# One Trainium2 block: attention's norm applied per token behind the output projection, two loads and two tables moved

## The chip, the cores and the metric

The kernel runs on one core of one Trainium2 chip. The metric is the device time of one execution in microseconds (us). Three runs of the kernel before took 1714.18, 1715.59 and 1716.85 us, median 1715.59. TensorE (PE in the profile) does matrix products and transposes, VectorE (DVE), ScalarE (ACT) and GpSimd (POOL) work on elements, SyncE (SP) issues most DMAs. TensorE has two clock levels, 1.2 and 2.4 GHz; the profile gives the granted clock as a share of the higher.

## The reference

One transformer block over 1024 tokens of width 1024, in float32. Its mixer is three mixers side by side, and what matters here is the join of attention's three dilated patterns, the norm of attention's 512 channels, and the output projection:

```python
    # dilated_attention: three patterns, weighted by their softmax sums
    w = jax.nn.softmax(jnp.stack(lses), axis=0)
    return jnp.sum(w[..., None] * jnp.stack(outs), axis=0)

    # the block
    y_a = rms_norm(y_a.reshape(B, S, ATTN_WIDTH).astype(x.dtype), attn_out_norm[l])
    x = x + jnp.concatenate([y_m, y_s, y_a], axis=-1) @ w_out[l]
    x = x + memory_cross_attention(rms_norm(x, norm_xattn[l]), rms_norm(mem, norm_mem[l]),
                                   xattn_w_q[l], xattn_w_kv[l], xattn_w_o[l])

    # rms_norm
    y = xf * lax.rsqrt(jnp.mean(xf * xf, axis=-1, keepdims=True) + RMS_EPS)
    return (y * gain.astype(f32)).astype(x.dtype)
```

The norm's factor is one number for each token, its gain one number for each channel.

## The kernel before, in words

The program is a row of stages with a barrier of all engines between them: input projection, mLSTM and S5 mixers (`mlstm_and_s5`), `attention`, `join_patterns`, the first `output_projection`, memory projections, memory attention, the second `output_projection`, router, 32 experts, combine. Each engine runs its own list in the order in which the code is written, and waits on semaphores. The mixers' output lies in `yT` with channels on partitions, as 8 blocks of 128 channels by 1024 tokens; blocks 4 to 7 are attention's.

`attention` works through 96 units (3 patterns, 8 tiles of 128 queries, 4 pairs of heads). For a unit TensorE makes two score products (L1532), VectorE adds the bias and takes the row maximum in one instruction (L1509, one operand in PSUM, one in SBUF), ScalarE takes the exponential (L1486), TensorE turns the result (L1544), VectorE copies it out of PSUM (L1517) and TensorE multiplies it by the values (L1561). SyncE loads at the stage's start the first pattern's bias (L1453, 1 MB), the first pattern's values (L1454, 2 MB), the rest of the bias, and more.

`join_patterns` weights and adds the three patterns. A first chain on VectorE (L1659 to L1674) makes the factors per token and head; TensorE turns them; GpSimd meanwhile builds a selecting table of zeros and ones (L1606, L1611), which ScalarE rounds (L1633). Then for 24 shares (2 halves of the tokens, 4 pairs, 3 patterns) TensorE spreads the factors over the channels (L1719) and VectorE multiplies (L1688). GpSimd adds the patterns, except the last addition of the second half, which is VectorE's (L1692). After that comes attention's norm: ScalarE squares (L1644), TensorE sums the squares over channels with a matrix of ones, so that every partition holds the sum (L1710), ScalarE takes the root over 128x512 elements (L1647), VectorE takes its reciprocal over as many (L1679) and scales by it and by the gain (L1681). This is done for each half of the tokens; the second half's is the last work of the stage.

`output_projection` rounds each operand into a high and a low part (ScalarE rounds, VectorE subtracts: L1783, L1816 for token tiles, L1795, L1822 for the weights), and for each of 8 token tiles makes two groups of 24 products (L96 to L98), one for each half of the output channels, in four PSUM banks in turn. VectorE adds each group to the residual (L1837), a norm follows (L1806 to L1849), and TensorE turns the scaled tile (L1861) one tile later. In the first of the two projections the norm of the 256 memory tokens (`Norm`: L139 to L180, its transposes L204) is put in between: ScalarE and VectorE do it ahead of tile 0's additions, TensorE behind the third group.

## Time and profile before

| | us |
|---|---|
| median of three runs | 1715.59 |
| the profiled execution | 1718.4 |
| its span in the profile | 1716.4 |
| TensorE busy | 1479.4 (86% of the span) |
| VectorE busy | 1095.3 (64%) |
| ScalarE busy | 796.1 (46%) |
| GpSimd busy | 170.6 (10%) |
| mean granted clock of TensorE | 0.933 |

A time inside the profile is counted from the span's start. Busy is the time in which an engine had an instruction in work; register, branch, semaphore and DMA-issuing instructions do not count. Attention runs from 368.1 to 520.8 us, the join to 573.8, the first output projection to 681.7. In a row of the timeline the bracket says how long the engine sat idle ahead of the instruction and what ended that.

### The profile page before, as it was taken

To read this page: it belongs to the slowest core of one execution; us is meant where nothing else is said; L and a number is where in the kernel's file an instruction comes from. 1 tells how busy PE (TensorE), PEld (TensorE's weight loads), DVE (VectorE), ACT (ScalarE), POOL (GpSimd) and SP (SyncE) were. 2 spreads that over 40 slices of the span, in tenths; PEclk is the share of its full clock that TensorE was granted. 3 is DMA by queue.
4 is the path that set the end of the run, shared out by engine and by line. 5 is a ranking of instruction groups with operands and counts; after the bars stand their busy time and mean duration, and the time that the engine had idled before them with its cause. 6 is when DMAs were issued, how large, how long until landed. Compare 5 with 4: busy or idle time off the path is not lost. (4 is left out here: it accounts for less than half of the span.)

```text
span 1716.4 us, 22902 instructions
## 1 busy us (share of the span) xinstructions
PE 1479.4 (86%) x8562; PEld 1208.9 (70%) x8562; DVE 1095.3 (64%) x1708; ACT 796.1 (46%) x1241; POOL 170.6 (10%) x125
## 2 busy tenths in 40 slices
PE   4988996959994798999989955999999999999950
PEld 3878885947672587988888814788778777877840
DVE  4315638768666643621464325988988988888847
ACT  4110004347782332511352212777777777777722
POOL 0000001100004000000000000111211211211103
PEclk9999999969996799999999975999999999999985
DMA  5112002133100230510700132999999999999937
GB/s 192 50 62 86 1 0 45 42 141 123 46 5 4 87 110 25 172 49 1 276 31 37 49 118 99 396 395 397 400 397 397 400 398 396 400 398 397 400 119 295
DMA packets 136319, 319.15 MB, mean 186 GB/s; under 512 B 8808, under 2 KB 27048, under 8 KB 135840
## 3 DMA queue, kind: packets, MB, share of 16 engines
q1 hardware_dynamic: 128496, 290.22, 45.2%
q0 software_dynamic: 7744, 27.86, 4.6%
q8 instruction: 52, 0.85, 0.2%
q14 instruction: 27, 0.22, 0.0%
HBM read 281.62 MB, written 35.85 MB: 185 GB/s over the span
## 5 line engine op out<-in xcount | busy, mean ns | idle before, releaser
L2556 DVE TENSOR_TENSOR gate_low<-raw_gate,gate_high 128x2048 fp32r<-128x2048 f32 x64 | 143.8, 2288 | 39.1 <-ACT gate_high L2515 39.1
L2556 DVE TENSOR_TENSOR down_low<-yT,down_high 128x2048 fp32r<-128x2048 f32 x64 | 143.8, 2288 | 32.5 <-ACT down_high L2515 32.5
L2515 ACT ACTIVATE down_high<-yT 128x2048 fp32r<-128x2048 f32 x64 | 119.1, 1909 | 82.8 <-DMA yT<-in_expert_w_down 82.8
L2515 ACT ACTIVATE gate_high<-raw_gate 128x2048 fp32r<-128x2048 f32 x64 | 119.0, 1908 | 73.1 <-DMA raw_gate<-in_expert_w_gu 42.4
L2556 DVE TENSOR_TENSOR up_low<-raw_up,up_high 128x2048 fp32r<-128x2048 f32 x64 | 143.4, 2281 | 1.2 <-ACT up_high L2515 1.1
L2515 ACT ACTIVATE up_high<-raw_up 128x2048 fp32r<-128x2048 f32 x64 | 119.0, 1908 | 22.6 <-DMA raw_up<-in_expert_w_gu 22.6
L96 PE MATMUL gate_bank<-gate_high,block_high 128*128 128x512 f32 x256 | 104.7, 409 | 14.6 <-DVE block_low L2562 14.6
L96 PE MATMUL down_bank<-down_high,hidden_high 128*128 128x512 f32 x256 | 103.2, 403 | 7.8 <-DVE down_low L2556 7.8
L1486 ACT ACTIVATE probs<-scores,attn_ends 128x128 f32<-128x128 f32 (+1 forms) x192 | 84.0, 439 | 41.0 <-DVE attn_ends L1509 41.0
L96 PE MATMUL up_bank<-up_high,block_high 128*128 128x512 f32 x256 | 103.0, 402 | 0.0
L98 PE MATMUL gate_bank<-gate_high,block_low 128*128 128x512 f32 x256 | 101.3, 396 | 0.0
L97 PE MATMUL gate_bank<-gate_low,block_high 128*128 128x512 f32 x256 | 101.3, 396 | 0.0
L98 PE MATMUL down_bank<-down_high,hidden_low 128*128 128x512 f32 x256 | 100.9, 394 | 0.0
L97 PE MATMUL down_bank<-down_low,hidden_high 128*128 128x512 f32 x256 | 100.9, 394 | 0.0
L98 PE MATMUL up_bank<-up_high,block_low 128*128 128x512 f32 x256 | 100.3, 392 | 0.0
L97 PE MATMUL up_bank<-up_low,block_high 128*128 128x512 f32 x256 | 99.6, 389 | 0.0
L2502 POOL COPY block_index<-indices 128x1 uint32 (+1 forms) x32 | 49.3, 1539 | 475.2 <-PE turn_bank L2664 419.2
L96 PE MATMUL gemm<-mix_xn_high,mix_w_high 128*128 128x512 f32 x224 | 89.9, 401 | 5.2 <-DVE mix_xn_low L180 3.1
L98 PE MATMUL gemm<-mix_xn_high,mix_w_low 128*128 128x512 f32 x224 | 89.4, 399 | 0.0
L97 PE MATMUL gemm<-mix_xn_low,mix_w_high 128*128 128x512 f32 x224 | 89.3, 399 | 0.0
L1509 DVE CUSTOM_DVE_ANT_0 scores<-as,attn_bias 128x128 f32<-128x128 f32 (+1 forms) x192 | 58.0, 349 | 45.0 <-PE as L1532 35.7
L1532 PE MATMUL as<-kT,qT 64*128 64x128 f32 (+1 forms) x384 | 68.4, 485 | 8.8 <-DVE attn_ends L1509 5.7
(438 smaller groups left out, 3561.0 us busy)
## 6 DMA issues: line engine op xcount, KB each, us to landing
raw_gate<-in_expert_w_gu SPq DMA_DIRECT2D x32, 2048.0 KB, 11.8
raw_up<-in_expert_w_gu SPq DMA_DIRECT2D x32, 2048.0 KB, 11.0
yT<-in_expert_w_down SPq DMA_DIRECT2D x32, 2048.0 KB, 11.8
y_dram<-yT SPq DMA_DIRECT2D x32, 512.0 KB, 11.3
y_dram<-y_zero SPq DMA_DIRECT2D x1, 8192.0 KB, 34.1
mix_chunks<-in_w_in SPq DMA_DIRECT2D x3, 2048.0 KB, 7.9
mixers_ring<-v_dram SPq DMA_DIRECT2D x3, 2048.0 KB, 11.1
mix_out_weights<-in_xattn_w_kv SPq DMA_DIRECT2D x6, 1024.0 KB, 5.7
```

Source lines behind the costliest of these rows:

```text
L96: pe.matmul(out, left_high, right_high, start=start, stop=False)
L97: pe.matmul(out, left_high, right_low, start=False, stop=False)
L98: return pe.matmul(out, left_low, right_high, start=False, stop=stop)
L1486: act.activation(pr[:, i % RING, q, 0:w], sx[:, i % RING, q, 0:w], ACT.Exp, scale=-1.0, bias=k.ends[:, n, h:h + 1], accum_out=k.ends[:, n, ...
L1509: dve.tensor_tensor_reduce(sx[:, i % RING, q, 0:w], sb[i % 2][q][:, 0:w], bias_of(p, t, h), -1.0, -NEG, ALU.add, ALU.min, k.ends[:, n, h:h ...
L1532: last = pe.matmul(sb[i % 2][q][:, 0:width(p, t)], columns(k.qT, p, t, j, q, False), columns(k.kT, p, t, j, q, True), start=True, stop=True)
L2502: pool.tensor_copy(index[:, :], k.indices[:, bass.ds(e, 1)]).then_inc(index_set, 1)
L2515: act.activation(half_of(k.parts[part][0], half).bitcast(F32R), half_of(k.raw[part], half), ACT.Copy)\
L2556: dve.tensor_tensor(half_of(k.parts[part][1], half).bitcast(F32R), half_of(k.raw[part], half), half_of(k.parts[part][0], half), ALU.subtra ...
```

## The change

Attention's output goes into the output projection without its norm. The gain of each channel is multiplied into rows 512 to 1023 of the projection's weights while they are rounded. The products of each output half are made in two groups: channels 0 to 511, which are added to the residual as before, and channels 512 to 1023, which are multiplied by a factor per token while they are added. That factor is made in the projection: GpSimd squares a token tile's attention channels, TensorE sums them over channels by four products with a column of ones, ScalarE takes the root and VectorE the reciprocal of 128x1 elements. The memory's norm moves behind tile 0 on ScalarE and VectorE, and behind the sixth group on TensorE; a PSUM bank goes to the sums, so the transposes have three banks in place of four. The join loses its norm, and its second-half sum goes to `yT`. GpSimd builds the selecting table and clears the factor pieces at the start of `attention`. The first pattern's bias is loaded in the mixers' stage into `yT`, behind the S5 outputs' products, and the values of the first two tiles are a load of their own.

```diff
+        yield 60
+        sp.wait_ge(sem["y_done"], 4)
+        sp.dma_start(k.first_bias, k.w["attn_bias"][:, :, 0:2 * BLK]).then_inc(sem["first_bias"], 16)
+        yield 95
+        sp.wait_ge(sem["first_bias"], 16)
...
-                first = slice(0, 2 * BLK)
-                sp.dma_start(bias[:, :, first], k.w["attn_bias"][:, :, first]).then_inc(bias_in[0], 16)
-                sp.dma_start(v[0], k.v_dram.rearrange("(t i) n -> i t n", i=P)).then_inc(v_in[0], 16)
-                rest = slice(2 * BLK, 5 * BLK)
-                sp.dma_start(bias[:, :, rest], k.w["attn_bias"][:, :, rest]).then_inc(bias_in[1], 16)
+                first_v = k.v_dram.rearrange("(t i) n -> i t n", i=P)
+                sp.dma_start(v[0][:, 0:2, :], first_v[:, 0:2, :]).then_inc(first_v_in, 16)
+                sp.dma_start(v[0][:, 2:, :], first_v[:, 2:, :]).then_inc(v_in[0], 16)
+                sp.dma_start(bias[:, :, :], k.w["attn_bias"][:, :, 2 * BLK:5 * BLK]).then_inc(bias_in, 16)
...
+                pool.memset(k.factor_pieces[:, :, :, :], 0.0)
+                pool.memset(k.join_select[:, :, :], 1.0).then_inc(select_made, 1)
+                for n, way in enumerate((1, -1)):
+                    pool.wait_ge(select_made, 2 * n + 1)
+                    for part in range(2):
+                        by_head = k.join_select[32 * part:32 * part + 32, :, :].rearrange("k i (q c) -> k i q c", q=2)
+                        pool.affine_select(out=by_head, in_=by_head, compare_op=ALU.is_ge, fill=0.0, base=0,
+                                           pattern=[[-2 * way, 3 * PAIRS], [-way, 2], [0, DH]], channel_multiplier=way)\
+                            .then_inc(select_made, 1)
...
-                dve.wait_ge(bias_in[0], 16)
...
+                    if m == 0:
+                        pe.wait_ge(first_v_in, 16)
+                    if m == 2 * PAIRS or (p and m % per_pattern == 0):
...
-                        act.activation(half(squares, j, h), half(y, j, h), ACT.Square).then_inc(squared, 1)
...
-                def finish(h):
-
-                    dve.wait_ge(root, h + 1)
-                    step(dve.reciprocal(inverse[:, h, :], inverse[:, h, :]))
-                    for j in range(PAIRS):
-                        step(dve.scalar_tensor_tensor(out=half(k.heads[2], j, h), in0=half(y, j, h),
-                                                      scalar=k.vec[:, gain0 + j:gain0 + j + 1], in1=inverse[:, h, :],
-                                                      op0=ALU.mult, op1=ALU.mult))
...
+                        step(dve.tensor_tensor(mine, half(k.heads[0], j, h), mine, ALU.add))
...
-                        last = pe.matmul(qb[h][:, :], ones[:, :], half(squares, j, h), start=(j == 0), stop=(j == PAIRS - 1))
...
+        parts = ((0, 4), (4, KT)) if first else ((0, KT),)
+        groups = [(h, c0, c1) for h in range(2) for c0, c1 in parts]
+        N = len(groups)
...
+                    for t in range(TT):
+                        if t:
+                            pool.wait_ge(summed, t)
+                        mine = tokens(t)[:, 4:KT, :]
+                        pool.tensor_tensor(squares[:, :, :], mine, mine, ALU.mult).then_inc(multiplied, 1)
...
+                def attn_norm(t):
+                    act.wait_ge(summed, t + 1)
+                    act.activation(attn_stat[:, t, 0:1], sums[:, t:t + 1], ACT.Sqrt, scale=1.0 / A_W, bias=eps[:, 0:1])\
+                        .then_inc(attn_root, 1)
...
+                        scale = k.vec[:, gain_of(c):gain_of(c) + 1] if first and c >= 4 else 1.0
+                        act.activation(w[0][:, h, c, :].bitcast(F32R), k.chunk(chunks[h], HALF)[:, c, :], ACT.Copy, scale=scale)\
...
                 round_tile(1)
                 if first:
-                    mem_norm.scalar(act)
+                    act.wait_ge(filled, 2)
+                    attn_norm(0)
                 for t in range(TT):
                     if 1 <= t < TT - 1:
                         round_tile(t + 1)
+                    if first and t < TT - 1:
+                        attn_norm(t + 1)
                     if t >= 2:
                         place(t - 2)
-                    act.wait_ge(added, 2 * t + 2)
+                    act.wait_ge(added, N * (t + 1))
...
+                    if first and t == 0:
+                        mem_norm.scalar(act)
...
+                        source = k.chunk(chunks[h], HALF)[:, c, :]
+                        if first and c >= 4:
+                            dve.scalar_tensor_tensor(out=w[1][:, h, c, :].bitcast(F32R), in0=source,
+                                                     scalar=k.vec[:, gain_of(c):gain_of(c) + 1], in1=w[0][:, h, c, :],
+                                                     op0=ALU.mult, op1=ALU.subtract).then_inc(w_low, 1)
...
+                        dve.wait_ge(attn_root, t + 1)
+                        dve.reciprocal(attn_stat[:, t, 1:2], attn_stat[:, t, 0:1]).then_inc(attn_inverse, 1)
+                        dve.wait_ge(attn_inverse, t + 1)
...
+                        if first and c0 == 4:
+                            dve.wait_ge(added, g)
+                            dve.scalar_tensor_tensor(out=part, in0=bank[g % 4][:, :], scalar=attn_stat[:, t, 1:2], in1=part,
+                                                     op0=ALU.mult, op1=ALU.add).then_inc(added, 1)
...
+                def sum_squares(t):
+                    pe.wait_ge(multiplied, t + 1)
+                    if t:
+                        pe.wait_ge(attn_root, t)
+                    for c in range(PAIRS):
+                        last = pe.matmul(sums[:, t:t + 1], squares[:, c, :], ones[:, 0:1], start=(c == 0),
+                                         stop=(c == PAIRS - 1))
+                    last.then_inc(summed, 1)
+
+                if first:
+                    pe.wait_ge(filled, 2)
+                    sum_squares(0)
...
+                    for n, (h, c0, c1) in enumerate(groups):
+                        g = N * t + n
                         if g >= 4:
                             pe.wait_ge(added, g - 3)
-                        for c in range(KT):
+                        if first and g == 7:
+                            mem_norm.wait_all(pe)
+                        for c in range(c0, c1):
                             if t == 0:
                                 pe.wait_ge(w_low, KT * h + c + 1)
                             last = split_product(pe, bank[g % 4][:, :], [part[:, t % 2, c, :] for part in tile],
-                                                 [part[:, h, c, :] for part in w], c == 0, c == KT - 1)
+                                                 [part[:, h, c, :] for part in w], c == c0, c == c1 - 1)
                         last.then_inc(product, 1)
-                        if first and g == 2:
+                        if first and g == 5:
+                            pe.wait_ge(added, 4)
                             mem_norm.tensor(pe)
-                    if first and t == 1:
-                        mem_norm.wait_all(pe)
+                        if first and n == 0 and t < TT - 1:
+                            sum_squares(t + 1)
```

TensorE at the border of the join and the first projection, before (jq: the norm's sums over a half of the tokens; mix_out_p: the projection's products):

```order
L1710 MATMUL jq<-mixers_ring,join_ones 128x512 x4
L1598 UNCONDITIONAL_BRANCH
L1852 UNCONDITIONAL_BRANCH
L96 MATMUL mix_out_p<-mix_out_whigh,mix_out_thigh 128x512
L97 MATMUL mix_out_p<-mix_out_wlow,mix_out_thigh 128x512
L98 MATMUL mix_out_p<-mix_out_whigh,mix_out_tlow 128x512
```

The same place now, the stage's first rows and then the place behind tile 0's first group of twelve products:

```order
L1610 UNCONDITIONAL_BRANCH
L1862 UNCONDITIONAL_BRANCH
L1881 MATMUL attn_sums<-sum_ones,attn_squares 128x1 x4
L96 MATMUL mix_out_p<-mix_out_whigh,mix_out_thigh 128x512
L97 MATMUL mix_out_p<-mix_out_wlow,mix_out_thigh 128x512
L98 MATMUL mix_out_p<-mix_out_whigh,mix_out_tlow 128x512
```

```order
L98 MATMUL mix_out_p<-mix_out_whigh,mix_out_tlow 128x512
L1881 MATMUL attn_sums<-sum_ones,attn_squares 128x1 x4
L96 MATMUL mix_out_p<-mix_out_whigh,mix_out_thigh 128x512
L97 MATMUL mix_out_p<-mix_out_wlow,mix_out_thigh 128x512
L98 MATMUL mix_out_p<-mix_out_whigh,mix_out_tlow 128x512
```

The norm's four wide products have gone from the join; a set of four products of one column (attn_sums) stands ahead of tile 0, and the next tile's set stands behind the first of tile 0's four groups.

ScalarE in the projection, from the rounding of the weights on, before (mix_out_whigh: the weights' high part; mem_stat and memory_high: the memory's norm; L1806 and L1808: tile 0's norm):

```order
L1795 ACTIVATE mix_out_whigh<-mix_out_weights 128x512 x16
L1783 ACTIVATE mix_out_thigh<-yT 128x1024
L139 ACTIVATE x_residual,mem_stat<-x_residual 128x1024 x2
L144 ACTIVATE mem_stat<-mem_stat 128x1 x2
L149 ACTIVATE memory_high<-mix_out_turn 128x4x128 x4
L1806 ACTIVATE yT,mix_out_stat<-x_residual 128x8x128
L1808 ACTIVATE mix_out_stat<-mix_out_stat 128x1
```

Now, from the rounding of token tile 1 on:

```order
L1773 ACTIVATE mix_out_thigh<-yT 128x1024
L1767 ACT_TABLE_LOAD
L1767 ACTIVATE attn_norm_stat<-attn_sums,sum_eps 128x1 x2
L1800 ACTIVATE yT,mix_out_stat<-x_residual 128x8x128
L1802 ACTIVATE mix_out_stat<-mix_out_stat 128x1
L139 ACTIVATE x_residual,mem_stat<-x_residual 128x1024 x2
L144 ACTIVATE mem_stat<-mem_stat 128x1 x2
L149 ACTIVATE memory_high<-mix_out_turn 128x4x128 x3
```

The roots of attention's sums (attn_norm_stat) and a table load stand behind the rounding of the second token tile, and the memory's norm stands behind tile 0's.

VectorE at the end of the join, before (jf: the spread factors; L1692: the last addition of a pair):

```order
L1692 TENSOR_TENSOR mixers_ring<-mixers_ring,yT 128x512
L1688 TENSOR_TENSOR mixers_ring<-mixers_ring,jf 128x512 x2
L1688 TENSOR_TENSOR yT<-yT,jf 128x512
L1692 TENSOR_TENSOR mixers_ring<-mixers_ring,yT 128x512
L1679 RECIPROCAL join_inverse<-join_inverse 128x512
L1681 SCALAR_TENSOR_TENSOR yT<-mixers_ring,vec,join_inverse 128x512 x4
```

Now:

```order
L1664 TENSOR_TENSOR yT<-yT,jf 128x512
L1668 TENSOR_TENSOR yT<-mixers_ring,yT 128x512
L1664 TENSOR_TENSOR mixers_ring<-mixers_ring,jf 128x512 x2
L1664 TENSOR_TENSOR yT<-yT,jf 128x512
L1668 TENSOR_TENSOR yT<-mixers_ring,yT 128x512
L1610 UNCONDITIONAL_BRANCH
```

The reciprocal and the scaling at the end are gone, and the addition writes to yT.

## Rows read from the trace of the kernel before

**Rows 1.** Windows: length, busy us (count) by engine, PE clock, DMA share, GB/s.

```profile
520.80:573.80 53.00, 25.77 (x48) 11.41 (x48) 36.65 (x48) 10.39 (x15) 23.71 (x20) 0.63 0.00 0
533.00:540.00 7.00, 7.00 (x14) 3.32 (x12) 7.00 (x13) 1.20 (x2) 5.66 (x5) 0.50 0.00 0
```

**Rows 2.** Timeline, attention's start: start, us, instruction, [idle before <-releaser].

```profile
374.52 0.29 DVE L1509 CUSTOM_DVE_ANT_0 scores<-as,attn_bias 128x128 f32<-128x128 f32 x1 [7.49 <-DMA attn_bias<-in_attn_bias]
368.20 1.23 PE L1532 MATMUL as<-kT,qT 64*128 64x128 f32 x8 [3.16 <-PEq L2869]
368.16 1.28 ACT L1486 ACT_TABLE_LOAD   x1 [8.91 <-PEq L2869]
374.85 0.40 ACT L1486 ACTIVATE probs<-scores,attn_ends 128x128 f32<-128x128 f32 x1 [5.41 <-DVE attn_ends L1509]
380.34 0.94 PE L1561 MATMUL ob<-probsT,mixers_ring 128*64 128x128 f32 x8
```

**Rows 3.** Timeline, first chain of the join, DVE and POOL.

```profile
522.18 0.36 DVE L1664 TENSOR_TENSOR join_parts<-join_factors,attn_ends 128x192 f32<-128x192 f32 x1 [0.43 <-ACT join_factors L1631]
523.68 1.10 DVE L1668 TENSOR_TENSOR join_factors<-join_factors,join_low 128x192 f32<-128x192 f32 x1
524.82 1.60 DVE L1672 CAST factor_pieces<-join_factors 128x192 fp32r<-128x192 f32 x1
526.45 1.77 DVE L1674 TENSOR_TENSOR factor_pieces<-join_factors,factor_pieces 128x192 fp32r<-128x192 f32 x1
522.92 6.82 POOL L1611 TENSOR_SCALAR_AFFINE_SELECT join_select<-join_select 32x1536 f32<-32x1536 f32 x4
```

**Rows 4.** Timeline, first share of the join, ACT and DVE.

```profile
529.77 1.48 ACT L1633 ACTIVATE select_rounded<-join_select 64x1536 fp32r<-64x1536 f32 x1 [7.62 <-POOL join_select L1611]
532.68 1.28 DVE L1688 TENSOR_TENSOR mixers_ring<-mixers_ring,jf 128x512 f32<-128x512 f32 x2 [4.45 <-PE jf L1719]
```

**Rows 5.** Timeline, second half of the join, DVE.

```profile
546.02 0.69 DVE L1692 TENSOR_TENSOR mixers_ring<-mixers_ring,yT 128x512 f32<-128x512 f32 x1 [4.29 <-POOL mixers_ring L1618]
556.87 1.28 DVE L1688 TENSOR_TENSOR mixers_ring<-mixers_ring,jf 128x512 f32<-128x512 f32 x2
560.21 1.28 DVE L1688 TENSOR_TENSOR mixers_ring<-mixers_ring,jf 128x512 f32<-128x512 f32 x2
569.68 3.12 DVE L1681 SCALAR_TENSOR_TENSOR yT<-mixers_ring,vec,join_inverse 128x512 f32<-128x512 f32 x4
```

**Rows 6.** Timeline, output projection, ACT and PE.

```profile
583.13 1.04 ACT L1783 ACTIVATE mix_out_thigh<-yT 128x1024 fp32r<-128x1024 f32 x1
576.90 0.77 PE L96 MATMUL mix_out_p<-mix_out_whigh,mix_out_thigh 128*128 128x512 f32 x1 [11.43 <-DVE mix_out_wlow L1822]
595.87 1.91 PE L204 MATMUL mix_out_turn<-ident,x_residual 128*128 128x128 f32 x16
605.12 0.50 PE L96 MATMUL mix_out_p<-mix_out_whigh,mix_out_thigh 128*128 128x512 f32 x1
616.95 0.48 PE L96 MATMUL mix_out_p<-mix_out_whigh,mix_out_thigh 128*128 128x512 f32 x1
```

**Rows 7.** Windows, the projection's tile 0, and tile 2.

```profile
576.00:582.00 6.00, 5.10 (x12) 4.06 (x13) 6.00 (x11) 6.00 (x12) 0.00 (x0) 0.50 0.94 358
582.00:590.00 8.00, 8.00 (x36) 6.57 (x36) 7.72 (x14) 4.66 (x10) 0.00 (x0) 0.98 0.22 88
605.10:617.00 11.90, 11.90 (x58) 9.90 (x57) 5.23 (x8) 3.27 (x6) 0.00 (x0) 1.00 0.73 250
```

**Rows 8.** Windows, the router's products with 48 columns (L2252).

```profile
1045.40:1052.50 7.10, 7.03 (x32) 6.87 (x32) 1.17 (x2) 0.00 (x0) 0.00 (x0) 0.50 0.00 0
```

**Rows 9.** Timeline and window, PE after its wait ahead of the second projection.

```profile
895.58 0.47 PE L96 MATMUL xa_out_p<-xa_out_whigh,xa_out_thigh 128*128 128x512 f32 x1 [4.23 <-DVE xa_out_wlow L1822]
896.30:899.80 3.50, 3.50 (x10) 2.67 (x10) 3.50 (x7) 3.50 (x8) 0.00 (x0) 0.51 0.00 0
```

**Rows 10.** Groups by line, memory norm's scaling.

```profile
L173 DVE SCALAR_TENSOR_TENSOR x_residual<-x_residual,mem_stat 128x1024 f32<-128x1024 f32 x2 | 2.6, 1285 | 0.1
```

More of the change, by code:

```diff
@@ L1407, in attention @@
         v_in = [st.sem(f"v_in{i}") for i in range(3)]
-        bias_in = [st.sem(f"bias_in{i}") for i in range(2)]
+        bias_in = st.sem("bias_in")
+        first_v_in, select_made = st.sem("first_v_in"), st.sem("select_made")
         scored, biased, exped, turned, evacuated, summed, rows_out = (st.sem("a_" + n) for n in (
@@ L1440, in bias_of @@
         def bias_of(p, t, h):
-            end = (2, 4, 5)[p] * BLK
-            return bias[:, h, end - width(p, t):end]
+            tile, end = ((k.first_bias, 2 * BLK), (bias, 2 * BLK), (bias, 3 * BLK))[p]
+            return tile[:, h, end - width(p, t):end]
         def values(p, t, h):
@@ L1601, in _ @@
             def _(pool):
-                pool.memset(ones[:, :], 1.0).then_inc(filled, 1)
-                pool.memset(eps[:, :], EPS).then_inc(filled, 1)
-                pool.memset(pieces[:, :, :, :], 0.0).then_inc(filled, 1)
-                pool.memset(select[:, :, :], 1.0).then_inc(select_made, 1)
-                for n, way in enumerate((1, -1)):
-                    pool.wait_ge(select_made, 2 * n + 1)
-                    for part in range(2):
-                        by_head = select[32 * part:32 * part + 32, :, :].rearrange("k i (q c) -> k i q c", q=2)
-                        pool.affine_select(out=by_head, in_=by_head, compare_op=ALU.is_ge, fill=0.0, base=0,
-                                           pattern=[[-2 * way, 3 * PAIRS], [-way, 2], [0, DH]], channel_multiplier=way)\
-                            .then_inc(select_made, 1)
-                def join(h, j):
-                    i = (h * PAIRS + j) * 3
-                    pool.wait_ge(mixed, i + 2)
-                    pool.tensor_tensor(half(y, j, h), half(y, j, h), half(k.heads[1], j, h), ALU.add).then_inc(joined, 1)
-                    if h == 0:
-                        pool.wait_ge(mixed, i + 3)
+                for i, (h, j, p) in enumerate(shares):
+                    if p == 1:
+                        pool.wait_ge(mixed, i + 1)
+                        pool.tensor_tensor(half(k.heads[0], j, h), half(k.heads[0], j, h), half(k.heads[1], j, h), ALU.add)\
+                            .then_inc(joined, 1)
+                    if p == 2 and h == 0:
+                        pool.wait_ge(mixed, i + 1)
                         pool.wait_ge(joined, 2 * j + 1)
-                        pool.tensor_tensor(half(y, j, h), half(y, j, h), half(k.heads[2], j, h), ALU.add).then_inc(joined, 1)
-                for h in range(2):
-                    for j in range(PAIRS):
-                        join(h, j)
+                        pool.tensor_tensor(half(k.heads[2], j, h), half(k.heads[0], j, h), half(k.heads[2], j, h), ALU.add)\
+                            .then_inc(joined, 1)
             @block.scalar
@@ L1732, in output_projection @@
         bank = [st.psum(f"{name}_p{i}", [P, HALF]) for i in range(4)]
[L1733 removed]
+        tb = [st.psum(f"{name}_turn{i}", [P, HALF]) for i in range(3)]
+        parts = ((0, 4), (4, KT)) if first else ((0, KT),)
+        groups = [(h, c0, c1) for h in range(2) for c0, c1 in parts]
+        N = len(groups)
         x_in = [st.sem(f"{name}_x_in{t}") for t in range(TT)] if first else []
@@ L1746, in output_projection, with gain_of @@
             mem, mem_gain = k.x[:, 6:8, :], k.x[:, 5, :]
+            squares = st.sbuf("attn_squares", [P, PAIRS, P])
+            ones, eps = st.sbuf("sum_ones", [P, 1]), st.sbuf("sum_eps", [P, 1])
+            attn_stat = st.sbuf("attn_norm_stat", [P, TT, 2])
+            sums = st.psum("attn_sums", [P, HALF])
+            filled, multiplied, summed, attn_root, attn_inverse = (
+                st.sem("attn_" + n) for n in "filled multiplied summed root inverse".split())
             mem_in, mem_gain_in = st.sem("mem_in"), st.sem("mem_gain_in")
             mem_norm = Norm(st, "mem", MT, lambda t: mem[:, t, :], mem_gain,
-                            lambda t, h: k.memory[0][:, 4 * h:4 * h + 4, t * P:(t + 1) * P], tb, k.x[:, 2:5, :],
+                            lambda t, h: k.memory[0][:, 4 * h:4 * h + 4, t * P:(t + 1) * P], tb + bank[3:4], k.x[:, 2:5, :],
                             st.sbuf("mem_stat", [P, MT, 4]), lambda eng, t: eng.wait_ge(mem_in, 16),
                             low=lambda t, h: k.memory[1][:, 4 * h:4 * h + 4, t * P:(t + 1) * P])
+        def gain_of(c):
+            return VECS["a_gain"][0] + c - 4
         def tokens(t):
@@ L1850, in _ @@
                                              op0=ALU.mult, op1=ALU.mult).then_inc(scaled, 1)
+                    if first and t == 0:
+                        dve.wait_ge(mem_gain_in, 16)
+                        mem_norm.vector(dve)
             @block.tensor
```

86 lines of the change are left out of this document (30 added, 56 removed).

## The prediction

> **What bounds the kernel now.** I read the page's busy shares first: TensorE 86% over the whole span, yet the change touches mainly stretches where it is idle. So I then read windows and timelines of three places.
>
> Attention's start: the first scores are done early, but VectorE's first bias addition starts at 374.52 after 7.49 us without work, ended by the bias load, and ScalarE's first exponential at 374.85 [rows 2]. A load bounds it.
>
> The join: 53.00 us with TensorE busy for 25.77 at clock 0.63 [rows 1]. At its head VectorE's chain runs beside GpSimd's selects, and its last three operations take 1.10, 1.60 and 1.77 us, where one of the same width took 0.36 [rows 3]. The first multiplication (532.68) waits for the spread factors, these for the rounded selecting table (529.77), this for GpSimd [rows 4]. In the first half VectorE has no gap (7.00 of 7.00 us), with GpSimd at 5.66 [rows 1]; then VectorE waits for GpSimd until 546.02 [rows 5]. The end is VectorE alone: reciprocal and four scalings up to 572.80 [rows 5].
>
> The projection's start: products begin at 576.90, 3.1 us behind the stage's start (573.80); the first 12 take 5.10 us at clock 0.50 (0.425 each), the next 36 take 8.00 at 0.98 (0.222 each) [rows 6, 7]. From then on TensorE bounds it, 616.95 - 605.12 = 11.83 us per token tile [rows 6].
>
> **Attention's start.** The bias load (1 MB) and its wait go to the mixers' stage, where SyncE has nothing queued behind them but the stage's own end. Next late is ScalarE's table load, 368.16 + 1.28 = 369.44 [rows 2]; the scores are ready by then and the bias is there. So the first exponential moves from 374.85 to about 369.45: -5.4 us. Two things could give it back. First, the values: the first value product moves to 380.34 - 5.4 = 374.9, 6.7 us behind the new load's issue. Before, 1 MB of bias took 374.52 - 368.2 = 6.3 us; the new load is half of that and first in the queue, so it is in time. Second, GpSimd: two clears and four selects now stand here. In the join they took 522.92 - 520.80 = 2.1 and 6.82 us [rows 3, 1], so they cover 368.2 to 377.1, and could slow VectorE as they did there. But attention's two VectorE operations read at most one operand from SBUF, like the join's multiplications, which kept VectorE at 7.00 us for 13 operations (0.54 each) beside GpSimd's additions [rows 1]. I take no slowing; if each VectorE operation waited for a select, the start would end at 377.1 with four operations done, about +1.1. Bounds: -5.5 (the table load stays) to +1.1.
>
> The Trainium skill ("SBUF — State Buffer", section "Who interferes with whom") says that a port pair shared by VectorE and GpSimd is an exclusive lock for the length of an instruction, taken by VectorE instructions with two inputs in SBUF and by its copies and casts in the two-port modes. Rows 3 agree: three operations stretched to about a select each (6.82 / 4 = 1.7). By this rule attention's additions stay free, and the sum stays as it is; but GpSimd's squares in the projection, beside VectorE's subtractions with two SBUF operands, would not, which is part of the second rival.
>
> **The join.** Removed at the head: the selects, so the three operations take 3 x 0.36 = 1.1 in place of 4.47 (-3.4) [rows 3], and the table's rounding no longer stands behind GpSimd. The first multiplication was at 532.68, 4.5 us behind the chain's end (526.45 + 1.77 = 528.22); the turns and pieces behind the chain remain, the wait for the table (to 531.25) does not. I estimate 527.5, so -5.2 (bounds -4.3 to -5.8). The first half then runs as before, five us earlier, and the second half's first addition moves from 546.02 to 540.8. Removed in the middle and at the end: squares, sums, roots, reciprocals, scalings. Three more pairs follow at 560.21 - 556.87 = 3.34 each [rows 5], and the last addition ends at 540.8 + 10.0 + 0.6 = 551.4, where 572.80 stood: **-21.4** (bounds -20.5 to -22). TensorE loses four products here that nothing but the norm waited for.
>
> **The output projection.** Times from the stage's start. Before, tiles 0 and 1 are done at 605.12 - 573.80 = 31.3 [rows 6, 1].
>
> *Tile 0 now.* GpSimd's squares need about 1.3 (additions of that size took 5.66 / 5 = 1.1 or a little more [rows 1]). Then comes a set of sums: four float32 products, of which the router's 16 products of 48 columns show as 32 records in 7.03 us at clock 0.50, 0.22 each [rows 8]. A set has 8 such records, 1.76 us at this clock and, halved, 0.88 at full. So the sums run from 1.7 to 3.5 and products begin at 3.6 (before 3.1). Group 0's 12 products end at 3.6 + 5.1 = 8.7. Behind them stands the set of tile 1, which waits for tile 0's root on ScalarE. That root is queued behind sixteen weight roundings and the rounding of tile 1, which ended at 583.13 + 1.04 = 584.17, or 10.37 [rows 6]; add a table load of 1.28 and a root of one column, 0.2 (estimate): 11.85. So TensorE, with 36 products behind the waiting set, stands for 3.1 us, a wait that was not there before. Then sums 0.9 and 36 x 0.222 = 8.0: 20.75. The clock can fall in that gap: in the second projection, after 4.23 us of waiting, ten products took 3.50 at clock 0.51, where 2.25 would do at full [rows 9], 1.25 lost in what is shown. For a whole fall I estimate 1.7, and as the gap is shorter I add half, 0.85 (0 to 2.4, group 1's 12 products at 0.425): 21.6.
>
> The Trainium skill ("TensorE: Matmul & The Clock Gate", section "HAM oscillation — how this bites in real kernels") tells of a kernel whose clock fell back at waits for data between groups of products. Taken as certain here, it sets the full 1.7 in place of 0.85, and the forecast is 0.85 us later; rows 9 show such a fall after a longer wait.
>
> *Tile 1.* 11.83 for products and turns as in tile 2, sums 0.9, the memory's transposes 1.7 (1.91 [rows 6] less the overlapping tail of the last), a wait for the memory norm, now begun behind tile 0's additions and still with two scalings of 1.285 on VectorE [rows 10], 0.6 (0 to 3, an estimate): 15.0. Together 36.6 against 31.3: **+5.3** (bounds +3.6 to +10.4, the upper if the squares starve, too).
>
> *Tiles 2 to 6.* One set each, 5 x 0.9 = **+4.5**. Lower bound 2.2, if a product of one column is half as long as one of 48; upper 8.75, if it keeps 1.75 at full clock. The rest is hidden: twice as many additions per tile on VectorE, which is busy for 5.23 us of tile 2's 11.90 [rows 7], and 16 weight scalings with the same shapes as before. Behind the last tile the reciprocal and the scaled addition hang on work that is done long before it.
>
> **Sum.** -5.4 - 21.4 + 5.3 + 4.5 = -17.0 us. The profiled execution took 1718.4 (span 1716.4 and 2.0 around it), so it would take 1701.4; it lies 2.8 over the median 1715.59, so the forecast is **1698.6**.
>
> **Rivals.**
>
> *A, the forecast:* 1698.6, own range 1695 to 1702.5. 57%.
>
> *B, the sums and the break cost more.* Sets keep 1.76 us (seven sets behind the first, 7 x 0.88 = 6.2 more) and the clock falls wholly in tile 0, or VectorE holds the squares there (0.85 more): 1698.6 + 7.0 = 1705.6. For: no row has products of one column; against: rows 8 at half clock should halve. 17%.
>
> *C, attention's start gives nothing,* since GpSimd's selects hold VectorE there or the first values land late: the 5.4 goes, 1704.0, and up to 1705.1 with the +1.1. For it the stretched operations of rows 3, against it the undisturbed ones of rows 1. This is also the case that the early load does not do what it says. 12%.
>
> *D, slower:* the sets break each tile's stream, and the clock falls in the tiles. At 1.2 GHz a product takes 0.425 in place of 0.222, so each us spent there loses about 0.5. The gains less the sums are 17.0 + 0.85; over the seven tiles with a set it decides at 2.5 us lost per tile, some 5 of 12.7 us at the lower clock. With half of each tile, 7 x 3.2 = 22.4 are lost: 1698.6 - 0.85 + 22.4 = 1720. Against: the products of tiles 2 and 3 keep 11.83 us, the full clock's rate, and clock 1.00, although each tile's turns break them [rows 6, 7]. 4%.
>
> *E, cheaper sums and no cold products:* sets at 0.44 and no fall of the clock, 1698.6 - 0.44 x 7 - 0.85 = 1694.7; with the other bounds 1693.5. 10%.
>
> **How the numbers follow.** The range from 1693.5 to 1706 holds A, E, and nearly all of B and C, and leaves out D and the sums of mishaps (B with C is 1711). 0.2%, or 3.4 us, is about what a measurement of this kernel can tell from no change. Faster by more than that is under 1712.2: A, B, C, E and their mixtures, 0.93. Within it 0.03, slower 0.04, from D.
>
> **What would show it.** Attention's first exponential near 369.4, with GpSimd's selects above the first additions and these still near 0.3 us. In the join three VectorE operations of about 0.36 at the head, and 31 to 32 us for the stage in place of 53.0. In the projection a gap of about 3 us on TensorE ahead of the second set of sums, ended by ScalarE's root, sets of about 0.9, token tiles of 12.7, clock 1.00 in these. Sets of 1.7, a clock below 1 in the tiles, or a first exponential at 374 and later would make the forecast wrong. So would a gain of the join under 20 us, which would mean that something other than GpSimd's additions sets the second half's pace.

## The result

The changed kernel took 1706.88 us (median of five runs, 1705.92 to 1707.26) where the kernel before took 1715.59: 8.7 us less, a ratio of 0.9954 (95% interval 0.9941 to 0.9967). The forecast was 1698.6, its range 1693.5 to 1706: the direction was right, half of the gain is missing. The profiled execution took 1707.26 us (span 1705.4), 11.1 less than that of before.

Both kernels were traced a second time. Each stage is measured from its first instruction to the next stage's; the join from its chain's first operation.

| difference after less before, us | forecast | first traces | second traces |
|---|---|---|---|
| input projection and mixers | 0 | -1.67 | -1.58 |
| attention | -5.4 | -5.48 | -5.55 |
| join | -21.4 | -21.00 | -20.97 |
| first output projection | +9.8 | +14.15 | +15.73 |
| memory stages, second projection, router | 0 | -0.43 | +0.81 |
| experts and last stage | 0 | +3.43 | +3.06 |
| span | -17.0 | -11.0 | -8.5 |

The two stretches that the change empties came as forecast. The profile after, attention's start (timeline of ScalarE, VectorE, GpSimd and TensorE: start, us, instruction, idle before):

```profile
366.49 1.28 ACT L1504 ACT_TABLE_LOAD   x1 [8.99 <-PEq L2895]
367.79 0.40 ACT L1504 ACTIVATE probs<-scores,attn_ends 128x128 f32<-128x128 f32 x1
367.37 0.29 DVE L1526 CUSTOM_DVE_ANT_0 scores<-as,yT 128x128 f32<-128x128 f32 x1 [2.02 <-PE as L1549]
369.42 0.28 DVE L1526 CUSTOM_DVE_ANT_0 scores<-as,yT 128x128 f32<-128x128 f32 x1
368.39 6.80 POOL L1489 TENSOR_SCALAR_AFFINE_SELECT join_select<-join_select 32x1536 f32<-32x1536 f32 x4
373.19 0.66 PE L1580 MATMUL ob<-probsT,mixers_ring 128*64 128x128 f32 x8
```

The first exponential follows the table load at once, 1.30 us into the stage, where it was 6.69 [rows 2]. GpSimd's selects lie over VectorE's additions, which keep 0.28 us. In the join (timeline of VectorE) the three operations that had taken 1.10, 1.60 and 1.77 us [rows 3] are short, and the end holds no reciprocal and no scaling [rows 5]:

```profile
516.53 0.36 DVE L1654 TENSOR_TENSOR join_factors<-join_factors,join_low 128x192 f32<-128x192 f32 x1
516.92 0.26 DVE L1657 CAST factor_pieces<-join_factors 128x192 fp32r<-128x192 f32 x1
517.22 0.36 DVE L1659 TENSOR_TENSOR factor_pieces<-join_factors,factor_pieces 128x192 fp32r<-128x192 f32 x1
520.31 1.29 DVE L1664 TENSOR_TENSOR mixers_ring<-mixers_ring,jf 128x512 f32<-128x512 f32 x2 [2.73 <-PE jf L1684]
543.99 0.69 DVE L1668 TENSOR_TENSOR yT<-mixers_ring,yT 128x512 f32<-128x512 f32 x1 [0.85 <-POOL mixers_ring L1617]
```

The first projection begins at 545.69. Its TensorE and ScalarE, timeline:

```profile
546.95 1.84 PE L1881 MATMUL attn_sums<-sum_ones,attn_squares 128*128 128x1 f32 x8 [7.01 <-POOL attn_squares L1761]
548.75 0.77 PE L96 MATMUL mix_out_p<-mix_out_whigh,mix_out_thigh 128*128 128x512 f32 x1
558.47 1.83 PE L1881 MATMUL attn_sums<-sum_ones,attn_squares 128*128 128x1 f32 x8 [4.27 <-ACT attn_norm_stat L1767]
573.12 0.95 PE L1881 MATMUL attn_sums<-sum_ones,attn_squares 128*128 128x1 f32 x8
585.50 0.48 PE L96 MATMUL mix_out_p<-mix_out_whigh,mix_out_thigh 128*128 128x512 f32 x1
598.23 0.48 PE L96 MATMUL mix_out_p<-mix_out_whigh,mix_out_thigh 128*128 128x512 f32 x1
548.73 2.54 ACT L1786 ACTIVATE mix_out_whigh<-mix_out_weights,vec 128x512 fp32r<-128x512 f32 x4
555.71 1.04 ACT L1773 ACTIVATE mix_out_thigh<-yT 128x1024 fp32r<-128x1024 f32 x1
558.06 0.26 ACT L1767 ACTIVATE attn_norm_stat<-attn_sums,sum_eps 128x1 f32<-128x1 f32 x1
```

and windows of the same place (length, busy us by engine, then TensorE's clock):

```profile
548.75:554.20 5.45, 5.45 (x13) 3.79 (x12) 5.45 (x8) 5.45 (x11) 1.24 (x1) 0.51 0.97 378
558.47:564.10 5.63, 5.63 (x17) 4.81 (x18) 2.39 (x4) 0.26 (x1) 1.04 (x1) 0.50 0.00 0
564.10:573.10 9.00, 9.00 (x40) 7.39 (x39) 2.45 (x5) 1.50 (x4) 0.00 (x0) 0.99 0.01 2
```

The wait ahead of the second set is there, ended by ScalarE's root as forecast, but 4.27 us long and not 3.1, and behind it the clock stays at 0.50 (the 1.2 GHz level) for 5.6 us: the set takes 1.70 us to the next product and nine products take 0.43 each. The second trace has the same wait, 5.07 us long, and 7.5 us at 0.50 behind it. The first set at full clock is that of 573.12, 0.82 to the next product. Tile 2 takes 598.23 - 585.50 = 12.73 us, against 11.83 [rows 6].

The experts' loop itself is as long as before, but the last border is not: between the copy of the last block (DVE) and the load of the final gain (SP, its DMA issues) stand in the timeline of before

```profile
1664.61 0.69 DVE L2571 COPY yT<-down_bank 128x512 f32<-128x512 f32 x1 [7.75 <-PE down_bank L98]
1671.14 0.35 SPq L2844 DMA_DIRECT2D yT<-in_final_norm  x1
```

and in that of after

```profile
1649.41 0.69 DVE L2597 COPY yT<-down_bank 128x512 f32<-128x512 f32 x1 [8.18 <-PE down_bank L98]
1659.51 0.35 SPq L2870 DMA_DIRECT2D yT<-in_final_norm  x1
```

6.5 us and 10.1 us, with no engine at work. The whole difference is one jump, that of TensorE's sequencer over the loop for overflowing experts, which is not entered here. The source view of that line (duration in ns, start), before and then after:

```profile
L2693 PEldq COMPARE_BRANCH  x1: 362/362/362, 1669.9 to 1669.9; - x1
L2719 PEldq COMPARE_BRANCH  x1: 3922/3922/3922, 1654.7 to 1654.7; - x1
```

The DMA view shows transfers of program code on two queues, on q8 of 16 KB each. Before had one of these at the border, behind the jump (window 1670.2 to 1671.6); after had one within the jump (1655.4 to 1656.4) and a second behind it (1659.2 to 1660.7). The two windows of after (packets, MB, share):

```profile
q8 instruction: 1, 0.02, 5.8%
q14 instruction: 1, 0.01, 2.0%
...
q8 instruction: 1, 0.02, 4.3%
q14 instruction: 1, 0.01, 2.1%
```

The mixers are shorter for a reason as far from the change: the gates' store to DRAM and the load behind it (SP) lie 3.55 us apart in the timeline of before

```profile
264.88 0.34 SPq L740 DMA_DIRECT2D gate_dram<-gateT  x1
268.43 0.54 SPq L743 DMA_DIRECT2D gi<-gate_dram  x1
```

and 1.80 us in that of after:

```profile
264.27 0.34 SPq L740 DMA_DIRECT2D gate_dram<-gateT  x1
266.07 0.54 SPq L743 DMA_DIRECT2D gi<-gate_dram  x1
```

Here, too, a code load is in the way. In before seven of the store's eight packets of 4 KB begin within 1.15 us of its issue and the eighth after 2.34, just as a 16 KB code load ends (0.95 to 2.36 us behind the issue). In after all eight begin within 1.15 us, though a code load runs then as well. The profile does not name the DMA engine of a packet, so that the eighth shares one with the code load is argued from these times.

### The profile page after: what moved, and what is told of

Read it like the earlier page. It is cut to its first block and busy times, and to the rows that moved or that the text cites. A ratio compares the mean times of both kernels' runs of the same rounds, so it can differ in the third digit from the quotient of the medians.

```text
span 1705.4 us, 23045 instructions
## 1 busy us (share of the span) xinstructions
PE 1479.6 (87%) x8610; PEld 1214.6 (71%) x8610; DVE 1093.8 (64%) x1722; ACT 793.0 (46%) x1239; POOL 179.8 (11%) x133
## 5 line engine op out<-in xcount | busy, mean ns | idle before, releaser
L1800 ACT ACTIVATE yT<-x_residual 128x1024 f32<-128x1024 f32 x16 | 17.0, 1061 | 128.1 <-DVE x_residual L1844 64.2
L96 PEld LDWEIGHTS gate_bank<-gate_high,block_high 128*128 128x128 f32 x256 | 48.8, 191 | 35.8 <-issue 20.3
## 6 DMA issues: line engine op xcount, KB each, us to landing
raw_gate<-in_expert_w_gu SPq DMA_DIRECT2D x32, 2048.0 KB, 11.8
yT<-in_expert_w_down SPq DMA_DIRECT2D x32, 2048.0 KB, 11.8
```

The lines of the kernel that those rows point to most:

```text
L96: pe.matmul(out, left_high, right_high, start=start, stop=False)
L1800: act.activation(tokens(t), k.x[:, t, :].rearrange("p (k n) -> p k n", k=KT), ACT.Square, accum_out=stat[:, t, 0:1]).then_inc(squared, 1)
```

## The experiments

**Chance or code: both kernels again.** No edit, a second trace of each.

> The kernel before, unchanged, for a second trace. In the first trace of before the border ahead of the last stage (from the issue of the last block store to the load of the final gain) took 1671.14 - 1665.37 = 5.8 us, in the changed kernel's 1659.51 - 1650.17 = 9.3 us. Theory 'chance': the border varies from execution to execution, so a second trace may give anything between. Theory 'layout': it belongs to the program's code and shows 5.8 here again, and 9.3 again in the changed kernel. Time by both: 1712 to 1719 us.

> The changed kernel, unchanged, for a second trace. 'Chance': the border ahead of the last stage differs from 9.3 us by a us or more. 'Layout': 9.3 again. Attention's start (first exponential 1.3 us behind the stage's first instruction), the join (33 us from attention's end) and the gap of 4.3 us in the projection's tile 0 are expected to repeat. Time 1706 to 1708 us, ratio 0.995.

Border 6.57 us in before and 10.05 in the changed kernel, the gates' round trip 3.50 and 1.80: both repeat to 0.05 us, so they belong to the program and not to the execution. What does vary is the store and load of attention's sums at the end of attention: 3.13 and 1.53 us in the two traces of before, 3.56 and 1.55 in those of the changed kernel. The two long ones have a 16 KB code load within them and the two short ones none; over the traces of all kernels here it is eight long ones (3.05 to 3.74) with such a load and six short ones (1.53 to 1.55) without. In these traces the runs gave 1714.46 and 1705.96 us (ratio of the latter 0.9945, 0.9928 to 0.9963).

**The wait in tile 0.** The set of tile 1 goes behind tile 0's third group:

```diff
-                        if first and n == 0 and t < TT - 1:
+                        if first and n == (2 if t == 0 else 0) and t < TT - 1:
                             sum_squares(t + 1)
```

> The changed kernel with the set of sums for tile 1 behind tile 0's third group in place of its first; all other sets stay where they are. Theory 'root in ScalarE's queue': TensorE's 4.27 us gap ahead of that set goes, the set runs at full clock (0.9 in place of 1.7) and the products behind it, too; tile 0's products end 3.1 + 5.1 + 36 x 0.222 + 0.9 = 17.1 us behind the stage's start in place of 24.7, so about -7.6 us, 1699. Rival 'weights': without the gap the products wait for the weights' low parts from VectorE (the last of them comes 13.2 us behind the stage's start), and less than 3 us is gained, 1704 or more.

1698.49 us, ratio 0.9897 (0.9876 to 0.9918), 7.5 less than the changed kernel in the same comparison. The projection takes 114.78 us in place of 122.10 and 122.87. TensorE has no gap there any more and the sets are short:

```profile
546.39 1.84 PE L1881 MATMUL attn_sums<-sum_ones,attn_squares 128*128 128x1 f32 x8 [7.02 <-POOL attn_squares L1761]
558.86 0.95 PE L1881 MATMUL attn_sums<-sum_ones,attn_squares 128*128 128x1 f32 x8
565.25 0.95 PE L1881 MATMUL attn_sums<-sum_ones,attn_squares 128*128 128x1 f32 x8
```

The rival 'weights' falls. One line moved gives nearly as much as the whole change.

**What a set costs.** In addition GpSimd folds the four blocks of squares into one, and TensorE sums one block:

```diff
+                        pool.wait_ge(multiplied, 3 * t + 1)
+                        pool.tensor_tensor(squares[:, 0:2, :], squares[:, 0:2, :], squares[:, 2:4, :], ALU.add).then_inc(multiplied, 1)
+                        pool.wait_ge(multiplied, 3 * t + 2)
+                        pool.tensor_tensor(squares[:, 0:1, :], squares[:, 0:1, :], squares[:, 1:2, :], ALU.add).then_inc(multiplied, 1)
...
-                    for c in range(PAIRS):
-                        last = pe.matmul(sums[:, t:t + 1], squares[:, c, :], ones[:, 0:1], start=(c == 0), stop=(c == PAIRS - 1))
+                    last = pe.matmul(sums[:, t:t + 1], squares[:, 0, :], ones[:, 0:1], start=True, stop=True)
```

> As the one with the set of tile 1 behind the third group, and in addition GpSimd adds the squares of the four channel blocks (128x256 and 128x128 additions) before TensorE sums them, so a set is one product in place of four. Theory 'a set costs its weight loads': a set of 0.82 us becomes about 0.2, 7 x 0.6 = 4.2 us less than the other, about 1695. Rival 'break': what a set costs is the break in the stream of products (the first product behind it takes longer), and it stays at 0.5 or more: under 2.3 us less. Second rival: GpSimd's three operations hold VectorE's subtractions and the additions come late: no gain or a loss.

1692.55 us, ratio 0.9866 (0.9847 to 0.9886). A tile takes 601.92 - 589.90 = 12.02 us, so a set costs about 0.2 (11.83 without one): its products, not the break, were the price. The projection shrinks by only 2.26 us, though seven sets save 0.7 each. The first products come later (4.3 us into the stage in place of 3.1), and in tile 1 TensorE now waits 1.18 us for the memory's norm, which starts 0.9 us later in the stage and whose first scaling takes 1.70 us beside GpSimd's folding where it took 1.28. TensorE's, GpSimd's and VectorE's timelines here:

```profile
570.17 1.06 PE L204 MATMUL mix_out_turn<-ident,x_residual 128*128 128x128 f32 x8 [1.18 <-DVE x_residual L173]
568.32 1.70 DVE L173 SCALAR_TENSOR_TENSOR x_residual<-x_residual,mem_stat 128x1024 f32<-128x1024 f32 x1
544.97 1.04 POOL L1761 TENSOR_TENSOR attn_squares<-yT 128x512 f32<-128x512 f32 x1
546.08 1.71 POOL L1763 TENSOR_TENSOR attn_squares<-attn_squares 128x256 f32<-128x256 f32 x1
547.87 0.79 POOL L1765 TENSOR_TENSOR attn_squares<-attn_squares 128x128 f32<-128x128 f32 x1
547.12 4.13 DVE L1828 TENSOR_TENSOR mix_out_wlow<-mix_out_weights,mix_out_whigh 128x512 fp32r<-128x512 f32 x4
554.51 2.48 DVE L1828 TENSOR_TENSOR mix_out_wlow<-mix_out_weights,mix_out_whigh 128x512 fp32r<-128x512 f32 x4
```

Four subtractions take 4.13 us beside GpSimd and 2.48 alone, and GpSimd's addition of 256 columns 1.71 us here and 0.73 at 561.76: each slows the other. That agrees with the exclusive lock of which the Trainium skill ("SBUF — State Buffer", section "Who interferes with whom") tells. The rest of this kernel's gain lies outside the projection: its last border is 6.53 us in place of 9.75, and TensorE's jump in it 0.36 us.

> As the kernel with the late set and the folded squares, but tile 0's own set stays four products (its folding on GpSimd stood in front of the first product: products began 4.3 us behind the stage's start in place of 3.1). Theory 'a set costs its weight loads, the folding its place': about 1.2 us less than with everything folded, 1691, if the last border keeps 6.5 us between the last block's copy and the final gain's load; with a second code load there (10.1 us) 1694.5.

With tile 0 left unfolded the first product is back at 3.06 us into the stage and the projection takes 110.36 us: 1691.53 us, ratio 0.9862 (0.9838 to 0.9887), 23.1 us less than the kernel before in the same comparison (the changed kernel: 8.7 in its own) and the fastest of this study. Against the folded one, 1.0 us is within the scatter. Of the stage's 2.16 us the earlier first product makes 1.3, and this shows the step. The stage's final turn makes 0.9 more and does not belong to it (1.10 us at full clock here, 1.96 at half in the folded one). A longer wait for the memory's norm, 1.86 us, and a clock that rose some 1.7 us sooner in tile 0 about cancel.

**The two confirmed steps, undone alone.** First the bias load back at attention's start, then the selecting table back in the join:

```diff
+                sp.dma_start(k.first_bias, k.w["attn_bias"][:, :, 0:2 * BLK]).then_inc(first_bias_in, 16)
                 first_v = k.v_dram.rearrange("(t i) n -> i t n", i=P)
...
+                    if i == 0:
+                        dve.wait_ge(first_bias_in, 16)
```

> The changed kernel with the first pattern's bias loaded again at attention's start, ahead of the values. If the prediction's step is right, the first addition waits for that load again and the first exponential comes 6.7 us behind the stage's first instruction in place of 1.3: +5.4 us. Rival: another thing (the values, the scores) limits the start, and the first exponential moves but attention's length does not, under 2 us.

> The changed kernel with the selecting table built again at the join's start. If the prediction's step is right, the three VectorE operations ahead of the turns take 1.1, 1.6 and 1.8 us again in place of 0.36, 0.26 and 0.36, and the first multiplication comes 11.8 us behind the chain's first operation in place of 6.6: +5.2 us in the join. Rival: the stretching came from something else than the selects, and the operations keep 0.36.

Both are single executions, 1710.81 and 1710.28 us, and are read by stages. Timeline with the bias back, VectorE's first addition:

```profile
372.64 0.29 DVE L1527 CUSTOM_DVE_ANT_0 scores<-as,yT 128x128 f32<-128x128 f32 x1 [7.30 <-DMA yT<-in_attn_bias]
```

Timeline with the table back, GpSimd's selects and VectorE's first multiplication:

```profile
513.97 6.94 POOL L1612 TENSOR_SCALAR_AFFINE_SELECT join_select<-join_select 32x1536 f32<-32x1536 f32 x4
524.15 1.28 DVE L1666 TENSOR_TENSOR mixers_ring<-mixers_ring,jf 128x512 f32<-128x512 f32 x2 [2.73 <-PE jf L1686]
```

With the bias back the first exponential comes 6.48 us into the stage in place of 1.30, +5.2; attention as a whole, without the varying round trip at its end, grows by 4.3, so some 1.3 of its 5.5 us belongs to other parts (the values' own load is one) that were not taken apart. With the table back the first multiplication comes 11.58 us behind the chain's first operation in place of 6.58, and the join is 37.01 us in place of 31.96: +5.0 where 5.2 was forecast.

**What moves the last border.** The folded kernel had lost instructions of TensorE and its border was short. So these were given back as 24 products that nobody reads, at the program's start; then as 24 products in the loop for overflowing experts, which is jumped over; and the changed kernel got 40 there:

```diff
+                for n in range(24):
+                    pe.matmul(gb[3][:, 0:1], k.ident[:, :], k.ident[:, 0:1], start=True, stop=True)
                 norm.tensor(pe, behind)
```

> The kernel with late set and all squares folded, with 24 products of one column at TensorE's start of the program, whose results nobody reads: as many instructions as the folding took out of TensorE's list, so every later instruction stands where it stood without folding. Theory 'layout': the last border is back at 10.1 us (last block's copy to the final gain's load) with a second code load in it, where it was 6.5 with folding. Rival 'folding itself': 6.5 as before. At the start the products may cost up to 2 us, read apart by stages.

> The changed kernel with 40 products more on TensorE in the block loop for overflowing experts, which is jumped over here: nothing more is executed, and only the code behind the jump (the last stage's) moves, by 160 instructions. Theory 'landing': the second code load in the last border depends on where the last stage's code stands, and the border changes from 10.1 to about 6.5 us. Theory 'approach': it depends on where the code ahead of the jump stands, which has not moved, and the border stays at 10 with two loads. Nothing else of the program should differ.

> The kernel with late set and all squares folded, with 24 products more in the same jumped-over loop, so that the last stage's code stands where it stood without folding, and the executed code ahead of it does not. 'Landing': border 10 us with two code loads. 'Approach': 6.5 with one.

| | last border, us | TensorE's jump in it, us | 16 KB code loads there | gates' round trip, us |
|---|---|---|---|---|
| folded | 6.53 | 0.36 | 1 | 3.54 |
| folded, 24 products at the start | 9.94 | 3.76 | 2 | 1.80 |
| folded, 24 jumped-over products | 9.80 | 3.62 | 2 | 1.80 |
| changed, 40 jumped-over products | 9.78 | 3.60 | 2 | 1.80 |

The last three took 1696.64, 1697.06 and 1707.95 us, one execution each. Folding as such is not the cause, since products that never run bring the long border back. Neither 'landing' nor 'approach' fits as I had put them: by 'landing' the 40 had to shorten the border, by 'approach' the 24 jumped-over ones had to leave it short. What fits all is the length of TensorE's code, jumped-over code included: counting products alone, the kernels with 0 to 3 more than before have the short border, those with 24 to 64 more the long one. The last two kernels test that in both directions (the second leaves out 24 products of the loop that is not entered):

> The kernel before, with 24 products more on TensorE in the jumped-over loop for overflowing experts; what is executed is unchanged. Theory 'size of the code': in the traces so far the long last border (10 us, two code loads) and the short round trip of the mixers' gates (1.8 us) come together, in every kernel whose TensorE list is as long as the changed kernel's or longer, jumped-over code included; so this kernel, too, shows 10 and 1.8 us in place of 6.5 and 3.5, and takes about 1.8 us more. Rival 'executed code': 6.5 and 3.5 us and no change of the time.

> The changed kernel without 24 of the 64 gate and up products in the jumped-over loop (which is never entered on these inputs; with overflowing experts its result would lack them). 'Size of the code': border 6.5 and round trip 3.5 us, as in before, so about 1.8 us less, 1704 to 1705: this would be the change's own effect, about -10.5. Rival: 10 and 1.8 us as in the changed kernel, 1706 to 1707.

Before with more unused code has the border at 9.62 us, the jump at 3.44 and the round trip at 1.82; the changed kernel with less has 6.58, 0.36 and 3.22, and takes 1704.05 us, ratio 0.9928 (0.9911 to 0.9944). The time of the first, 1716.56 against 1715.14, is no clear difference (ratio 1.0005, 0.9994 to 1.0017), and the interval of the second overlaps that of the changed kernel; the traces carry both marks. So the code's length is shown to set both, the border by the jump. At the gates, in all five traces with the long round trip, one packet of the store begins as a 16 KB code load ends (2.0 to 2.3 us behind the issue), and in the nine others none does. Why the length decides whether that packet meets the load, and at which length the jump turns from 0.36 to 3.4 us and more, stays open.

## Why the prediction was wrong

*Attention's start and the join:* -5.4 and -21.4 forecast, -5.5 and -21.0 measured, by the mechanism that was worked out; and undoing the load and the table alone gives back 4.3 of the one and 5.0 of the other. GpSimd's selects did not slow attention (rival C falls).

*The sets:* 0.82 us at full clock against 0.88, and tiles 2 to 6 cost 4.7 against 4.5. The halving from rows 8 held.

*Tile 0, the term that was mis-sized: the first failed step.* The forecast gave +5.3 for tiles 0 and 1 and the trace +8.5 (39.81 us to tile 2 against 31.28), all in tile 0. The wait was seen with its cause. The first product came 0.5 us earlier than forecast (3.06), and its group took 5.45 us in place of 5.1 (before's took 5.26; rows 7 cut its end off), so the wait began 0.2 us earlier; but the root came 0.8 us later: the roundings with a scale take 2.54 us for four where those without take 2.17, which I had called the same, and the root 0.26. Larger is the clock. I had set the set behind the wait at full clock (0.9, it took 1.70) and the fall at half of 1.7 us (nine products lost 1.85). In rows 9 the clock was at 0.51 behind a wait of 4.23 us; this wait, 4.27 and not 3.1, is the same case. For 3.1 us half was not a bad price: behind the 3.03 to 3.10 us of waiting ahead of the stage's final turn, that turn took 1.09 to 1.10 us in six of the traces here and 1.81 to 1.97 in eight. And the loss is not one number: in six traces with this wait, the stretch from the set behind it to the next set took 14.1 to 15.4 us, where 11.8 is its length at full clock (estimate from the late set's rows). The Trainium skill ("TensorE: Matmul & The Clock Gate", section "HAM oscillation — how this bites in real kernels") has groups of products start at the lower clock after waits for data; the windows at 0.50 behind the gap agree. The whole fall is half of rival B; its other half, sets that keep 1.76 us, did not come. With the set moved and no wait, the whole projection costs 6.8 us over before; the forecast's 9.8 had the wait in it. A last 0.9 us falls at the stage's end, where the final turn ran at the lower clock (1.97 us in place of 1.10). That one is not the change's own: before with more unused code shows 1.97, too, and the changed kernel with less 1.09.

*The second failed step: the rest of the program, put at nothing without a reason.* The sum held no term for borders that the change doesn't touch. The last border cost 3.6 us (the stages with it 3.43) and the gates gave back 1.7, both with the code's length. The Trainium skill ("Runtime: NRT & Kernel Launch", section "Instruction fetch mechanics") says that a taken branch to code outside of what is loaded waits for a fetch by DMA; the jump of 3.92 us with a code load within it agrees with that, against 0.36 us and a code load behind it.

*From the profile to the median.* I carried over that the profiled execution lies 2.8 us above the median. That of the changed kernel lies 0.4 above, which is 2.4 us of the miss. The store and load at attention's end, long in both first traces and short in both second ones, do not make it. The second traces lie 0.1 and 0.3 us below their medians, and there the same amount stands in the stages: the projection costs 15.73 us in place of 14.15, and the memory stages to the router 0.81 in place of -0.43. In the projection it is the clock, which rose 3.7 us behind before's first product in place of 5.3, and stayed at 0.50 behind the changed kernel's wait for 7.5 us in place of 5.6. So part of what the forecast missed is the scatter of the clock between executions, which one trace of before could not show.

Together, by the first traces: 4.35 (projection) + 3.43 - 1.67 (code) - 0.1 (all the rest) + 2.4 (median) = 8.4, against 1706.88 - 1698.6 = 8.3.

## What to carry to other kernels

A small operation put into TensorE's stream can cost more by what it waits for than by what it takes (here 7.3 us for one wait and the low clock behind it, against 0.8 for a set): look at what is queued ahead of its producer on the other engine, place it where its operand is long done, and price a gap of some us with the lower clock behind it. Where a norm's sums over partitions must be made on TensorE, folding them on an idle engine first can pay (here 0.7 us for each set), except at a stage's start and where that engine slows another that is waited for. Before a change is credited with a few us, compare the stages it does not touch, in two traces: here the last border grew by 3.6 us and the gates' round trip shrank by 1.7 because TensorE's code became longer.

## What the runs showed that I had not expected

- Code that never runs moves a border: the last one was 6.5 to 6.6 us in five traces and 9.6 to 10.1 in the other nine, in step with the length of TensorE's code. TensorE's jump over the loop took 0.36 us in the five and 3.44 to 3.92 in the nine, and the whole trace holds 52 code loads of 16 KB in the five and 53 in the nine.
- A store to DRAM and the load that waits for it came in two sizes, 1.5 to 1.8 and 3.0 to 3.7 us; at the gates the size went with the program, at attention's end it changed from one execution to the next, and each long one has a 16 KB code load within it.
